# Two decoder blocks on one core: where the embedding stages split their weights and square their embeddings

### What is the reference?

```python
def rmsnorm(x, g):
    xf = x.astype(jnp.float32)
    y = xf * lax.rsqrt(jnp.mean(xf * xf, axis=-1, keepdims=True) + EPS)
    return (y * g.astype(jnp.float32)).astype(x.dtype)

# first block, at the end of both layers (after a feed-forward sublayer)
        h = rmsnorm(x, g_ple_pre[i])
        e = jax.nn.sigmoid(h @ w_ple_gate[i]) * (p[i].astype(x.dtype) @ w_ple_proj[i])
        x = x + rmsnorm(e, g_ple_post[i])

# second block, at the end of its one layer, the end of the program
        ple_gate = jax.nn.sigmoid(rms_norm(x, g_ple_gate[l]) @ w_ple_gate[l])
        ple = rms_norm(p[l].astype(x.dtype) @ w_ple_proj[l], g_ple_post[l])
        x = x + ple_gate * ple
```

### What does the change do?

Three things. In all embedding stages the first held unit is split inside the update of x instead of at the start of the stage. In stages 3 and 7 the splits of the next stage's third and fourth unit go behind the sums of y's squares and behind the first gate of the second half. In the last stage the squares of the embeddings (0 to 5) and their sums are made inside the update, the matmul with ones goes ahead of the second group of gates instead of into it, and the last two held splits of ScalarE follow `scalar_x_scale`.

```diff
         def tensor_last(e, s):
 
             tensor_first_gates(e, s)
+            e.wait_ge(*vec.at("embedding_sum", DC - 1))
+            e.wait_ge(*act.at("x_scale", s))
+            e.matmul(ps[7][:], ones, ES[:, 0, :], start=True, stop=True).then_inc(*pe.done(("embedding_squares",)))
             units = [W[s, "gate", 1, kp] for kp in range(4)]
...
-                        if i == 0 and kp == 1:
-                            e.wait_ge(*vec.at("embedding_sum", DC - 1))
-                            e.wait_ge(*act.at("x_scale", s))
-                            e.matmul(ps[7][:], ones, ES[:, 0, :], start=True, stop=True).then_inc(*pe.done(
-                                ("embedding_squares",)))
@@ scalar_end, before an embedding stage
                 split_high(e, W[s + 1, "gate", 0, 2])
+                scalar_embedding_squares(e, s + 1, range(4))
                 scalar_input(e, s + 1, 1, 2)
                 split_high(e, W[s + 1, "gate", 0, 3])
                 scalar_embeddings(e, s + 1, 4, 5)
+                split_high(e, held_units[s + 1][0])
+                scalar_embedding_squares(e, s + 1, (4, 5))
                 scalar_input(e, s + 1, 1, 3)
                 scalar_embeddings(e, s + 1, 6, 7)
...
+        def scalar_embedding_squares(e, s, chunks):
+
+            for n in chunks if s == LAST else ():
+                e.wait_ge(*act.at("embedding", s, n))
+                e.activation(ES[:, n, :], E[:, n, :], ACT.Square).then_inc(*act.done(("embedding_square", n)))
@@ scalar_ple
-            split_high(e, held_units[s][0])
             split_high(e, held_units[s][1])
...
             square(0, 4)
-            split_high(e, units[2])
             for n in (6, 7):
                 gate(0, n)
                 square(0, n - 1)
             square(0, 7)
-            split_high(e, units[3])
+            split_high(e, units[2])
             gate(1, 4)
             square(1, 4)
+            split_high(e, units[3])
             ln_exp_table(e)
@@ scalar_last
-            for n in range(DC):
-                e.wait_ge(*act.at("embedding", s, n))
-                e.activation(ES[:, n, :], E[:, n, :], ACT.Square).then_inc(*act.done(("embedding_square", n)))
-            for u in held_units[s]:
-                split_high(e, u)
+            scalar_embedding_squares(e, s, (6, 7))
+            split_high(e, held_units[s][1])
             scalar_x_scale(e, s)
+            split_high(e, held_units[s][2])
+            split_high(e, held_units[s][3])
@@ vector_end_before_gates
             vector_x_sum(e, s + 1, 1, 1)
+            vector_embedding_sums(e, s + 1, range(1, 4))
             split_low(e, W[s + 1, "gate", 0, 3])
             vector_low(e, s + 1, 1, 2)
+            split_low(e, held_units[s + 1][0])
             vector_x(e, s, 1, 3)
             vector_x_sum(e, s + 1, 1, 2)
+            vector_embedding_sums(e, s + 1, (4, 5))
             vector_low(e, s + 1, 1, 3)
             vector_x_sum(e, s + 1, 1, 3)
...
+        def vector_embedding_sums(e, s, chunks):
+
+            for n in chunks if s == LAST else ():
+                e.wait_ge(*act.at("embedding_square", n))
+                if n == 1:
+                    e.wait_ge(*act.at("embedding_square", 0))
+                else:
+                    e.wait_ge(*vec.at("embedding_sum", n - 1))
+                e.tensor_tensor(ES[:, 0, :], ES[:, 0, :], ES[:, n, :], ALU.add).then_inc(*vec.done(("embedding_sum", n)))
@@ vector_ple
-            for u in held_units[s]:
+            for u in held_units[s][1:]:
                 split_low(e, u)
...
             vector_y_sum(e, s, 0, 4)
-            split_low(e, units[2])
             gate(0, 7)
...
             vector_y_sum(e, s, 0, 7)
-            split_low(e, units[3])
+            split_low(e, units[2])
             gate(1, 4)
             gated(1, 4)
+            split_low(e, units[3])
             for m in range(3):
@@ vector_last
-            split_low(e, W[s, "gate", 1, 0])
             split_low(e, W[s, "gate", 1, 1])
-            e.wait_ge(*act.at("embedding_square", 0))
-            for n in range(1, DC):
-                ... (the seven sums)
+            vector_embedding_sums(e, s, (6, 7))
             split_low(e, W[s, "gate", 1, 2])
             split_low(e, W[s, "gate", 1, 3])
```

### What does the profiler show before the change?

One profiled execution on the slowest core, in us unless ns is written; L12 is line 12 of the kernel. 1 busy time (PEld: TensorE's weight loads), 2 busy tenths in 40 slices (PEclk: granted clock), 3 DMA queues, 4 the chain that ended last, 5 costly groups with the idle time before them and its releaser, 6 DMA issues.

```text
span 2874.8 us, 35356 instructions
## 1 busy us (share of the span) xinstructions
PE 2846.0 (99%) x14262; PEld 2381.3 (83%) x14262; DVE 1546.2 (54%) x2263; ACT 1149.9 (40%) x1819; POOL 37.6 (1%) x39
## 2 busy tenths in 40 slices
PE   8999999999999999999999999999999999999998
PEld 7888897598888898888986788888887889888887
DVE  5443456755442575442557564433766756766337
ACT  4232343653232563231535543223643545323235
POOL 0000000000000000000000000000001100000000
PEclk9999999999999999999999999999999999999999
DMA  4333323133333223333232223333233323332331
GB/s 150 95 96 102 122 59 79 33 95 104 98 100 96 81 82 109 96 97 100 82 90 53 88 81 95 98 100 110 74 85 89 95 77 99 102 100 92 110 110 59
DMA packets 201122, 264.91 MB, mean 92 GB/s; under 512 B 34688, under 2 KB 154368, under 8 KB 200960
## 3 DMA queue, kind: packets, MB, share of 16 engines
q1 hardware_dynamic: 200816, 262.46, 29.9%
q10 hardware_dynamic: 144, 0.19, 0.0%
HBM read 258.41 MB, written 2.10 MB: 91 GB/s over the span
## 4 chain that ended last, share of the span: by engine, by line
PE 91%; DVE 4%; ACT 3%; DMA 1%; issue 1%; SPq 0%; ACTq 0%; DVEq 0%
PE banks L536 28%; PE banks L538 28%; PE banks L537 28%; PE banks L940 1%; PE banks L962 1%; DVE WL L439 1%; ACT WH L434 1%; PE banks L999 1%; PE banks L951 1%; DVE Y L1709 1%; DVE X L1715 0%; DMA raw<-in_w_ple_gate 0%; DMA raw<-in_w_o 0%; PE banks L1003 0%; ACT HH L1185 0%
## 5 line engine op out<-in xcount | busy, mean ns | idle before, releaser
L536 PE MATMUL banks<-HH,WH 128*128 128x512 f32 (+1 forms) x3176 | 1159.2, 365 | 13.0 <-DVE HL L1626 11.8
L537 PE MATMUL banks<-HH,WL 128*128 128x512 f32 (+1 forms) x3176 | 1149.0, 362 | 0.0
L538 PE MATMUL banks<-HL,WH 128*128 128x512 f32 (+1 forms) x3176 | 1148.7, 362 | 0.0
L439 DVE TENSOR_TENSOR WL<-raw,WH 128x1024 fp32r<-128x1024 f32 (+1 forms) x482 | 580.9, 1210 | 1022.0 <-ACT WH L434 1021.3
L434 ACT ACTIVATE WH<-raw 128x1024 fp32r<-128x1024 f32 (+1 forms) x482 | 500.8, 1044 | 1037.3 <-PE banks L538 824.7
L536 PEld LDWEIGHTS banks<-HH,WH 128*128 128x128 f32 x3176 | 602.3, 190 | 110.6 <-DVE WL L439 12.5
L537 PEld LDWEIGHTS banks<-HH,WL 128*128 128x128 f32 x3176 | 602.6, 190 | 92.7 <-issue 1.9
L538 PEld LDWEIGHTS banks<-HL,WH 128*128 128x128 f32 x3176 | 602.5, 190 | 91.5
L536 PE MATMUL banks<-HIDH,WH 128*128 128x512 f32 (+1 forms) x1056 | 377.7, 358 | 0.0
L538 PE MATMUL banks<-HIDL,WH 128*128 128x512 f32 (+1 forms) x1056 | 376.9, 357 | 0.0
L537 PE MATMUL banks<-HIDH,WL 128*128 128x512 f32 (+1 forms) x1056 | 376.8, 357 | 0.0
(11 more groups left out here) (253 smaller groups left out, 1932.8 us busy)
## 6 DMA issues: line engine op xcount, KB each, us to landing
raw<-in_w_up SPq DMA_DIRECT2D x264, 256.0 KB, 3.1
raw<-in_w_down SPq DMA_DIRECT2D x112, 512.0 KB, 3.5
raw<-in_w_gate SPq DMA_DIRECT2D x168, 256.0 KB, 2.8
raw<-in_w_in SPq DMA_DIRECT2D x68, 512.0 KB, 3.7
raw<-in_w_ple_gate SPq DMA_DIRECT2D x24, 512.0 KB, 3.7
raw<-in_w_out SPq DMA_DIRECT2D x16, 512.0 KB, 3.7
raw<-in_w_rg_out SPq DMA_DIRECT2D x8, 512.0 KB, 3.5
raw<-in_w_o SPq DMA_DIRECT2D x8, 512.0 KB, 3.5
```

The costliest lines, as they stand in the source:

```text
L439: e.tensor_tensor(WL[tile_of[u]][:, 0:n], raw[raw_of(u)][:, 0:n], WH[tile_of[u]][:, 0:n].bitcast(F32), ALU.subtract).then_inc(*low.done((u,)))
L536: e.matmul(o, wh, ah, start=start, stop=False, skip_group_check=skip)
L537: e.matmul(o, wl, ah, start=False, stop=False, skip_group_check=skip)
L538: return e.matmul(o, wh, al, start=False, stop=stop, skip_group_check=skip)
```

### How fast was the old version?

| what | value |
|---|---|
| time, median of 3 runs | 2878.59 us (2878.07 to 2879.46) |
| time of the profiled execution | 2876.87 us |
| its span | 2874.8 us |
| mean granted TensorE clock over the span | 0.998 |
| TensorE busy | 2846.0 us (99%) |
| VectorE busy | 1546.2 us (54%) |
| ScalarE busy | 1149.9 us (40%) |
| granted clock, 2070 to 2075 us (stage 7) | 0.66 |
| granted clock, 2850 to 2855 us (stage 10) | 0.70 |
| longest wait of TensorE from 2817 us on | 4.0 us |

### What was predicted before the run?

TensorE, busy 99% of the span, was taken as the bound, so only stalls and slow matmuls could be won back. Gains of 3.3 plus 0.6 us, near 3.9 us, gave 2874.8 us, range 2871.5 to 2877.6 us (8 in 10).

### Faster or slower?

The edit hardly moved the run time (-0.28%).

| | before | changed |
|---|---|---|
| median of 8 runs | 2878.32 us (2877.55 to 2879.46) | 2870.14 us (2869.46 to 2871.34) |
| profiled execution | 2876.87 us | 2870.94 us |
| its span | 2874.8 us | 2868.9 us |

The ratio of the times is 0.9972, with a 95% interval of 0.9963 to 0.9981: 8.2 us less, in an interval of some 5.5 to 10.6 us. The two traces differ by 5.9 us. The traces therefore say where the time went, and the medians how much it is.

A forecast was written before the change was run, and what follows sets the result against it.

The forecast's parts named there:

- about 4 us had been counted: Last stage: VectorE, nearly full to the end, would start its gates about 4 us earlier and not take the gain back.
- The cause named for the long wait: Last stage: TensorE stands 3.98 us before the matmul with ones because seven sums of 5.46 us lie between VectorE's held splits.
- The new wait for the sum of x's squares: Last stage: sum ready near 2837.1 us, wanted by TensorE near 2835.6 us, so a new stall of some 1.5 us.
- the forecast of 3.3 us: Last stage's gain: about 4 us if the shorter new stall does not lower the clock, 2.5 us if it does.
- Stages 3 and 7: The 2.27 us stall mostly goes, some 2.5 us appears at the next stage; -0.5 to +1 us each, 0.3 us middle.
- 3.3 + 0.6 us: Whole kernel: 3.3 us gained in the last stage plus 0.6 us in stages 3 and 7, near 3.9 us.
- The way to the other side: All three new stalls bring slow matmuls and splits delay the last stage's gates: gains eaten, time about 2879.5 us.

### Why was the prediction wrong: the last stage gave more, and for one more reason than was seen?

**The main cause.** The time fell by 8.2 us (2878.32 to 2870.14 us), and most of it in the last stage. There TensorE had stood 3.98 us before the matmul that sums the embeddings' squares, and had then run slow matmuls of 0.63 us; both are gone, and the end of the program, from the last update of x on (the last stretch), takes 4.8 us less (73.49 to 68.67 us in the two traces). With stages 3 and 7 as before and only the last stage changed it still took 68.68 us, and the time was 5.4 us below before. The wait had two causes side by side. The seven sums (5.46 us on VectorE) came late, behind eight squares of 4.26 us on ScalarE; and the scale of x stood on ScalarE behind splits that waited 3.97 and 0.87 us for their loads. With the scale moved alone TensorE still waited 2.06 us for the last sum and the last stretch fell by 1.2 us only. With the scale alone put back into the changed kernel TensorE waited 1.89 us for the scale and the stretch was 3.7 us longer; with squares and sums put back it waited 4.86 us and the stretch was 6.0 us longer. As the changed kernel stands, with its matmul over the squares ahead of the second group of gates, it needs both. Whether it would with that matmul at its old place stays open, as no run had this: by an estimate from the rows the scale would have been ready just in time there once squares and sums had moved, since both its readiness with the late place and the old demand for it lie 43.4 us behind the start of the last update.

**What bounds the kernel.** That TensorE, busy 99% of the span, can win back its waits and the slow matmuls behind them held in the last stage, but only as far as VectorE keeps up. With the scale moved alone TensorE's last matmul came 3.1 us earlier against the last update and the program ended only 1.2 us earlier, as VectorE began its gates no earlier (47.7 us behind the start of the update). In the changed kernel the gates begin 43.0 us behind it, 4.7 us earlier (about 4 us had been counted). In stages 3 and 7 the chain of the update on ScalarE and VectorE decides how much of the waits counts, as is shown below.

**The cause named for the long wait** was only half right. The prediction read the sums between the splits on VectorE as what TensorE waited for. The timeline's own bracket named the scale of x on ScalarE as the releaser; it was ready at 2848.6 us, the last sum at 2846.8 us. The Trainium skill, page "PSUM — Partial Sum Buffer", section "Engine vs sequencer instructions", calls the queues of ScalarE and VectorE strictly first in, first out. The trace agrees: squares were summed over the partitions and ready for the scale from about 2836.5 us on, and ScalarE took them up at 2846.86 us, after the fourth split.

**The new wait for the sum of x's squares** was put at 1.5 us and measured 0.47 us. The sum came 2.6 us later relative to the last update (2.95 us had been counted), and TensorE had work in the gap: the matmul for the first half of the tokens, 0.59 us, which the prediction had tied to the same moment as the second. No slow matmuls followed (granted clock 1.00 from 2835 to 2865 us), while the forecast of 3.3 us was the middle between about 4 us without them and 2.5 us with them. This term was mis-sized, and with it the last stage: 3.3 us forecast, 4.8 us measured. The wait itself is real. With the early split of the last stage put back it does not show, and the last stretch takes 67.91 us, 0.8 us less in the trace; the medians do not tell the two kernels apart.

**Stages 3 and 7** were forecast at 0.3 us each, because the slow matmuls would move with the wait to the next stage. They did: the wait of 2.27 us became one of 1.94 us before the next stage's first input (some 2.5 us was forecast), and the granted clock from 2080 to 2085 us was 0.72 where it had been 1.00. VectorE's first work of the update came 1.3 us earlier against the start of the stretch (about 1 us was forecast). Measured over all traces, from the update of x before the stage to its last sum of y's squares, the stages gave 0.9 us each, in the upper half of what was counted (-0.5 to +1 us). What was mis-sized is the part of the early held split. With the new order undone and the early split kept, the two stretches still took 74.05 and 74.34 us in one run, against a mean of 75.1 us with neither, and the granted clock stayed at 1.00. On top of the early split the new order moves the wait, and what it brings forward the slow matmuls take back, as forecast: with both parts, the one stretch without slow matmuls took 73.55 us, and the seven with them 74.1 to 74.3 us.

**The sum and the range.** 3.3 + 0.6 us were forecast; the traces show about 4.8 + 1.8 us = 6.6 us. The remaining 1.6 us to the medians lies within the spread of single runs of either kernel (1.9 us) and inside the interval of the ratio, and no part is assigned to it. By the medians the last stage alone gave 5.4 us, which leaves 2.8 us for stages 3 and 7. The range ended at 2871.5 us, 1.4 us short: its fast end was set by the same two terms that were too small.

**The way to the other side** was that all new waits bring slow matmuls and the splits delay the gates of the last stage. In stages 3 and 7 the slow matmuls came; in the last stage neither happened, as VectorE began its gates 4.7 us earlier against the last update (2849.00 - 2801.31 = 47.7 us, and 2843.21 - 2800.23 = 43.0 us).

### What carries over to other kernels?

When an instruction waits for two operands, work out when each is ready before pricing the removal of one: here the scale and the sum were 1.8 us apart, the scale's move alone was worth 1.2 us, all but the scale's move 1.1 us, and the whole change 4.8 us of the last stretch. Then look at the engine that ends the program: here VectorE kept 1.9 of the 3.1 us that TensorE had won with the scale's move alone. On an engine that works in order, put a short result that another engine waits for ahead of any instruction that waits for a load. Where an update chain on two other engines sets the pace of TensorE, taking a wait away earlier only lets it arrive earlier at the next one.

### What did the runs show of the hardware beyond what was expected?

The fall of the clock did not follow the length of the wait before it. After a wait of 2.06 us (the scale moved alone) the granted clock stayed at 1.00 and matmuls took 0.39 us; after one of 1.89 us (the scale put back) they took 0.63 us and the clock was 0.80 in the 5 us from 2845 us on. After 1.71 us in stage 7 (old order of the later splits) it stayed at 1.00. The changed kernel and the one with the early split of the last stage undone run the same program up to the last update. In stage 3 the first, after a wait of 1.92 us, ran 15 matmuls of 256 columns at 0.41 to 0.42 us instead of 0.28 us (granted clock 0.66 from 1045 to 1050 us); the second, after 1.94 us, ran none and kept 1.00. In stage 7 both waited 1.94 us and ran 15 and 14 slow ones, which began 1.7 us behind the wait in the first and 0.6 us behind it in the second. Whether slow matmuls come, and where, differs between executions of the same work. The matmuls of 512 columns start 0.23 us apart at the higher level and 0.43 us apart at the lower, which is some 2.2 and 1.2 columns per ns, and values such as 0.72 are means over a stretch that has both. The Trainium skill, page "TensorE: Matmul & The Clock Gate", section "What's actually happening", names these two levels, 2.4 and 1.2 GHz; the rows agree with the lower, and with the higher within a tenth.
